# A prompt-and-decode step of a hybrid attention, recurrence and pooling network: delta-rule products joined over 64 rows, attention jobs reordered, dense side work moved

## The chip, the cores and the metric

The kernel runs on one core of a Trainium2 chip. The metric is device time in microseconds (us). The kernel before takes 3009.63 us, the median of 3 runs (3008.36 to 3015.21).

## What is computed

The model has two layers of width 1024. It advances a prompt of 16 + 1024 tokens and, beside it, 8 samples of 4 new tokens each (32 tokens). Layer 0 projects the normalised input and feeds two mixers: an attention over a compressed cache (8 heads, of which the kernel takes two at a time, a *pair*), and a recurrence of 8 heads with a 64x64 state each. Layer 1 pools a causal window of past rows. Each layer ends in a wide network of 4096 units. Cut to the parts that the change touches:

```python
def step(S, inp):                      # the recurrence ("delta rule"), per token and head
    r, w, k, v, a, b = inp
    sa = einsum('...vk,...k->...v', S, a)              # what is removed
    S = S * w + sa (x) b + v (x) k                     # decay, removal, new value x key
    return S, einsum('...vk,...k->...v', S, r)         # output
...
x = x + mixer(rms_norm(x, g_mix_pre))
x = x + rms_norm(square(relu(rms_norm(x, g_ffn_pre) @ w_up)) @ w_down, g_ffn_post)
...
new pool state of the samples = last 15 rows of (old rows, new rows), 8 samples x 15 rows x 1024
```

Outputs are the new activations, the new caches and states; `pool_s` is the last line.

## The kernel before, in words

All tensors are float32. Large products go as three passes over a high and a low part of each operand (`three_passes`, L239: high x high, high x low, low x high); a high part is called a *head* (rounded by ScalarE, ACT), the low part a *tail* (made by VectorE, DVE, or GpSimd, POOL). Five stages follow each other, each a block of its own that ends before the next starts: project, recurrence, prompt attention, sample attention, dense.

**Project** (L244 on; 0 to 258 us). 20 slabs of weights by three tiles of 358 tokens. SyncE (SP) issues in this order: slab 0, tiles 0, 1, 2 of the input (`x_tile`), slab 1, constants, further slabs. ACT's order at the start is `head(0), x_heads(0), x_heads(1), head(1), x_heads(2)`, L382 to L386; a tile's `x_heads` (L347) makes eight heads, and DVE the tail of each (L412). POOL makes a slab's tail (L400) after its head.

**Recurrence** (L494 on; 272 to 733 us). Eight full turns of 128 tokens and a last turn (number `B_FULL`) for the rest and the samples. A turn holds four chunks j of 32 tokens, on 32 partitions each (`row(j)`). PE inverts the chunk systems (L689 to L709), makes the removed part (L728, copied by ACT to `wg`, L985) and the transfer matrices (L745, by DVE to `TT`), and then joins all (L755 to L781):

- `step_inside` (L749 to L755) adds into each chunk's state key x value and removal vector x removed part: two products over 32 rows per chunk and head, 64 in a turn;
- `y_inside` (L757 to L765) does the same for the outputs, with the masked products `MK` and `MB`: 64 more;
- `step(j)` (L767 to L775) adds the transfer of the old state, chunk after chunk, each waiting for the copy of the chunk's state before (ACT L995); `y_state(j)` (L777 to L782) reads each old state.

A float32 product is two matrix instructions in the trace. PE's order in a turn is written by hand (L799 to L813):

```python
step_inside((0, 1))
step(0)
step_inside((2, 3))
...
y_inside((0, 1))
step(1)
y_inside((2, 3))
y_state(0); step(2); y_state(1); y_state(2); step(3)
```

SP is idle in this stage: at its start it loads constants and, in 1 MB, the samples' states into `S_s` (L582), all counted by `rw_loaded` (64). `S_s` and `eyes_s` are used by the samples alone, after turn 8.

**Prompt attention** (L1396 on; 733 to 1053 us). Four pairs of heads with N = 18 steps each; a step makes the scores of one block for one head, their softmax, transposes (`flip`, L1540) and values (L1553, L1555). Nine *jobs* (`JOBS`, L164) make the projections of the next pair: one `rest` (the 48 columns behind the first 1024), four `q` (queries; six matrix products of 512 columns, L1366), two `k`, two `v`. They run in steps 0, 1, 2, 3, 4, 6, 8, 10, 12 of the pair before (`JOB_AT`), are copied out of bank 7 by ACT (`evacuate`, L1592 on), and a step later DVE turns the positions (`rotate`, L1685 to L1687, three operations for a `q` job).

**Dense** (L2166 on; 1258 to 3011 us). The work is cut into slots of one slab each; 24 slots of output projection come first (L2442), then layer 0 and layer 1, each with tiles 0 and 1 together (64 slabs of some 8.2 us) and then tile 2 alone (64 slabs of some 4 us). Side work is placed by the offset o of a slot from the end of the products it follows: normalisations (`sums`, ACT `root`, DVE `invert` at L2676, PE `spread` at L2372), adds (L2683, L2692), tails (L2705), pooling. `spread(FFN0(t))` stands at o == 7 (L2397). The tails of layer 1's input, `tails(1, t, ...)`, stand at o = 25 to 28 (L2812), two chunks of 1024/8 channels in each slot. SP's queue holds the loads of the slabs (L2316), the saves of finished split slabs (L2302), and, at slab 23 of layer 1, the stores of `pool_p` and `pool_s` (L2333 to L2336); `pool_s` is written straight out of the tile `full`, whose rows of 15 values (60 bytes) stand apart.

## Time and profile before

| | us |
|---|---|
| median of 3 runs | 3009.63 |
| profiled execution, its own time | 3012.79 |
| its span | 3011.1 |
| TensorE (PE) busy | 2809.7 (93%) |
| VectorE (DVE) busy | 1397.8 (46%) |
| ScalarE (ACT) busy | 882.0 (29%) |
| GpSimd (POOL) busy | 433.3 (14%) |

The span runs from the first to the last instruction; 1.7 us of the execution's own time lie around it. Busy times overlap between engines. PE is the engine with the least idle time, so a stage's length is PE's busy time plus PE's waits; how fast PE's busy time goes is set by the granted clock, of which the rows show two levels, 1.00 (2.4 GHz) and 0.50 (1.2 GHz); values between are mixtures over time. A bracket such as `[13.42 <-DVE ds_y L2844]` is an engine's idle time ahead of an instruction and what ended it.

### The profile page before, as it was taken

The numbers are of one execution on the slowest core, as the hardware profiler recorded it, in microseconds if no ns is written. First come the engines' busy times: TensorE is split into PE (matmuls) and PEld (weight loads), VectorE is DVE, ScalarE is ACT, GpSimd is POOL, SyncE is SP. The second block draws the span as 40 slices with busy tenths as digits, with TensorE's granted clock in tenths as the row PEclk, the third lists the DMA queues.
The fourth block names the chain that finished last, engine by engine and source line by source line (L and its number), as shares of the span: only waits on it lengthen the run. The fifth ranks groups of instructions, "written<-read, shape, count | busy, mean of one in ns | idle before, by whom it ended". The sixth has DMA issues, their size and how long they took to land.

```text
span 3011.1 us, 64886 instructions
## 1 busy us (share of the span) xinstructions
PE 2809.7 (93%) x28245; PEld 2557.5 (85%) x28245; DVE 1397.8 (46%) x2580; ACT 882.0 (29%) x1740; POOL 433.3 (14%) x538
## 2 busy tenths in 40 slices
PE   8998888789999889899999999999999899999998
PEld 8997667676666666699999999989899899999998
DVE  3565445545555443345443444454545454443323
ACT  3102333332344343354222222121222232221111
POOL 1132222220000043230000000222211010001111
PEclk9998777776889889899999999999999999999999
DMA  3111000002000076345555565767665965556876
GB/s 125 42 43 46 4 4 4 4 4 71 10 10 1 1 229 217 122 143 191 192 194 202 197 203 194 246 209 239 210 204 194 124 213 195 195 205 243 271 258 209
DMA packets 114893, 426.47 MB, mean 142 GB/s; under 512 B 29553, under 2 KB 52498, under 8 KB 81202
## 3 DMA queue, kind: packets, MB, share of 16 engines
q1 hardware_dynamic: 88498, 264.82, 28.1%
q0 software_dynamic: 26112, 157.50, 15.5%
q8 instruction: 223, 3.65, 0.5%
q14 instruction: 60, 0.49, 0.1%
HBM read 280.61 MB, written 141.66 MB: 140 GB/s over the span
## 4 chain that ended last, share of the span: by engine, by line
PE 52%; DVE 2%; DMA 1%; issue 1%; ACT 1%; SPq 0%; POOL 0%; DVEq 0%; POOLq 0%
PE ps L239 47%; PE ps L2442 3%; PE ps L2382 1%; PE ps L2372 1%; DMA ds_split<-split_slabs 1%; DMA ds_raw<-w_mlp_dram 0%; PE ps L2362 0%; SPq L2302 0%; DVE ds_y L2683 0%; DVE ds_x L2692 0%; DMA ds_third<-split_slabs 0%; DVE ds_h L2705 0%; ACT ds_split L2497 0%; DVE ds_y L2844 0%; DVE ds_split L2671 0%
## 5 line engine op out<-in xcount | busy, mean ns | idle before, releaser
L239 PE MATMUL ps<-ds_h,ds_split 128*128 128x358 f32 (+1 forms) x4080 | 687.6, 328 | 13.9 <-DVE ds_y L2844 13.4
L239 PE MATMUL ps<-ds_u,ds_split 128*128 128x358 f32 (+1 forms) x4104 | 688.9, 328 | 11.1 <-DVE ds_y L2844 6.3
L239 PEld LDWEIGHTS ps<-ds_h,ds_split 128*128 128x128 f32 x4080 | 675.7, 190 | 17.8 <-DVE ds_split L2671 13.7
L239 PEld LDWEIGHTS ps<-ds_u,ds_split 128*128 128x128 f32 x4104 | 676.3, 189 | 16.2 <-issue 9.7
L2844 DVE TENSOR_TENSOR ds_y<-ds_y,ps 128x358 f32<-128x358 f32 (+1 forms) x336 | 173.2, 525 | 305.8 <-PE ps L239 305.4
L2611 ACT ACTIVATE ds_rl<-ds_rl 128x358 f32<-128x358 f32 (+1 forms) x192 | 96.6, 503 | 691.5 <-DVE ds_rl L2838 691.5
L2497 ACT CAST ds_split<-ds_raw 128x1024 fp32r<-128x1024 f32 x151 | 158.2, 1048 | 405.8 <-PE ps L239 255.6
L2838 DVE SCALAR_TENSOR_TENSOR ds_rl<-ps,ds_rstd 128x358 f32<-128x358 f32 (+1 forms) x192 | 101.6, 529 | 363.5 <-PE ps L239 358.7
L2671 DVE TENSOR_TENSOR ds_split<-ds_raw,ds_split 128x1024 fp32r<-128x1024 f32 x151 | 184.9, 1225 | 153.0 <-ACT ds_split L2497 153.0
L239 PE MATMUL ps<-h,in_split 128*128 128x358 f32 (+1 forms) x1440 | 240.9, 328 | 13.5 <-DVE h L412 13.5
L239 PEld LDWEIGHTS ps<-h,in_split 128*128 128x128 f32 x1440 | 236.6, 189 | 15.2 <-issue 11.6
L2849 DVE TENSOR_TENSOR ds_u<-ds_rl,ds_u 128x358 fp32r<-128x358 f32 (+1 forms) x192 | 101.3, 528 | 112.6 <-ACT ds_u L2613 112.6
L2648 POOL DMA_DIRECT2D ds_third<-split_slabs x43 | 23.1, 536 | 895.1 <-DMA split_slabs<-ds_split 763.7
L1830 POOL DMA_DIRECT2D sa_C<-pool_dram x128 | 68.9, 539 | 447.8 <-issue 442.9
L2442 PE MATMUL ps<-ds_zh,ds_split 128*128 128x358 f32 (+1 forms) x384 | 100.8, 340 | 0.9 <-PEq L1832 0.9
L2613 ACT CAST ds_u<-ds_rl 128x358 fp32r<-128x358 f32 (+1 forms) x192 | 94.4, 492 | 6.1
L1965 DVE COPY z<-ps 128x512 f32<-128x512 f32 (+1 forms) x80 | 50.9, 638 | 97.2 <-PE ps L1865 96.9
L239 PE MATMUL ps<-ds_h,ds_third 128*128 128x356 f32 x528 | 90.4, 326 | 2.6 <-DMA ds_third<-split_slabs 2.6
L239 PE MATMUL ps<-ds_u,ds_third 128*128 128x356 f32 x504 | 87.9, 330 | 3.6 <-DVE ds_rl L2838 2.9
L1865 PEld LDWEIGHTS ps<-const,sa_C 128*128 128x128 f32 x576 | 64.1, 144 | 31.6 <-issue 24.6
L239 PEld LDWEIGHTS ps<-ds_h,ds_third 128*128 128x128 f32 x528 | 86.4, 188 | 3.6 <-DMA ds_third<-split_slabs 3.2
L239 PEld LDWEIGHTS ps<-ds_u,ds_third 128*128 128x128 f32 x504 | 83.2, 191 | 5.6 <-DVE ds_rl L2838 3.1
(376 smaller groups left out, 3782.7 us busy)
## 6 DMA issues: line engine op xcount, KB each, us to landing
split_slabs<-ds_split SPq DMA_DIRECT2D x128, 1024.0 KB, 4.8
ds_split<-split_slabs POOLq DMA_DIRECT2D x85, 1024.0 KB, 5.1
ds_raw<-w_mlp_dram SPq DMA_DIRECT2D x128, 512.0 KB, 5.7
ds_third<-split_slabs POOLq DMA_DIRECT2D x43, 1024.0 KB, 5.1
sa_C<-pool_dram SPq DMA_DIRECT2D x128, 144.0 KB, 3.2
sa_C<-pool_dram POOLq DMA_DIRECT2D x128, 144.0 KB, 3.2
ds_raw<-w_out_dram SPq DMA_DIRECT2D x24, 512.0 KB, 3.5
in_raw<-w_in_dram SPq DMA_DIRECT2D x20, 512.0 KB, 3.5
```

The source lines that it names most:

```text
L239: last = self.nc.tensor.matmul(out, w[:, a, k, m], rhs[:, b, rk, at:at + c], start=(start and n == 0), stop=(stop and n == 2))
L1830: engine.dma_start(C[:, t % SLOTS, j:j + 1, :], io["pool"][bass.ds(page, 1)].rearrange("a p m -> p a m")).then_inc(pages_in[lane][t % SLOT ...
L1865: last = nc.tensor.transpose(ps[:, bank, q * P:q * P + P], rows_in[:, n * P:n * P + P], ident)
L1965: last = copy(cT[:, t % 2, w.start:w.stop, :], ps[:, bank, 0:len(w) * P].rearrange("p (n c) -> p n c", n=len(w)))
L2442: end = mm(ps[:, slot % 2, 0:wide(t)], split[slot % 2][:, a, k, :], by, start=(k == 0 and n == 0), stop=(k == KC - 1 and n == 2))
L2497: nc.scalar.copy(to[:, 0, :, :], raws[m % 2][:, :, :]).then_inc(g["slab_heads"].sem, 1)
L2611: nc.scalar.activation(rl[:, e % 2, 0:wide(n)], rl[:, e % 2, 0:wide(n)], ACT.Square).then_inc(g["u_squared"].sem, 1)
L2613: nc.scalar.copy(u[:, 0, r, u_cols(n)], rl[:, e % 2, 0:wide(n)]).then_inc(g["u_head"].sem, 1)
L2671: tt(to[:, 1, :, :], raws[m % 2][:, :, :], to[:, 0, :, :].bitcast(F32), ALU.subtract).then_inc(g["slab_tails"].sem, 1)
L2838: stt(out=rl[:, e % 2, 0:c], in0=ps[:, bank, 0:c], scalar=0.0, in1=rstd[:, cols(n)], op0=ALU.max, op1=ALU.mult).then_inc(g["emptied"].sem, 1)
L2844: tt(y[:, m, cols(n)], y[:, m, cols(n)], ps[:, bank, 0:c], ALU.add).then_inc(g["emptied"].sem, 1)
L2849: tt(u[:, 1, r, u_cols(n)], rl[:, e % 2, 0:wide(n)], u[:, 0, r, u_cols(n)].bitcast(F32), ALU.subtract).then_inc(g["u_tail"].sem, 1)
```

## The change

- Project: tile 0 of the input is loaded as two halves (channels 0 to 3 and 4 to 7) with a counter each, and `x_heads(2)` is moved ahead of `head(1)` on ACT.
- Recurrence, full turns: in `step_inside` and `y_inside` the two products over 32 rows become one over 64. Their operands are stacked: `KB` holds keys and removal vectors, `VW` values and the negated removed part, `MKB` the two masked products. The stacks lie in `S_s` and `eyes_s`. SP fills them by 20 transfers per turn inside the chip's SBUF memory; the removed part is written by ACT in four extra operations, and its copies to `wg` are halved in width. PE makes all four chunks' `step_inside` first, waits for their end, and only then `step(0)`; it also waits for `y_inside` before `y_state(0)`. The samples' states are loaded after the last full turn's `y_inside`.
- Attention: the order of the jobs is `q, q, q, q, rest, k, k, v, v` and their places relative to the boundary of the pairs are -3, -2, -1, 1, 2, 4, 6, 8, 10, so three `q` jobs of the next-but-one pair come at the end of a pair. For pair 1 the first three fall into step 0. ACT waits for the last scores (first job) and for the last values (`rest`) of the pair before.
- Dense: `spread(FFN0(t))` at o == 8; `tails(1, t, ...)` at o = 28, 27, 28 on for t = 0, 1, 2; ACT copies the samples' 15 rows to a dense place (`kept_rows`, in `ext[2]`), SP waits for that and stores `pool_p` and `pool_s` at slab 25 instead of 23.

```diff
-                    x_tile(0)
+                    for ks, arrived in ((slice(0, KC // 2), x_in[0]), (slice(KC // 2, KC), x_rest)):
+                        sp.dma_start(x0[:, ks, 0:CTILES[0][1]], io["xc"][:, ks, 0:CTILES[0][1]]).then_inc(arrived.sem, 16)
...
                     x_heads(1)
+                    x_heads(2)
                     head(1)
-                    x_heads(2)
...
+            VW, KB = S_s[:, 0:2, :, :], S_s[:, 2:4, :, :]
+            MKB = eyes_s[:, 0, :, :].rearrange("k h (n t) -> k n h t", n=2)
...
+                    def stack(to, of, name, swapped):
+
+                        for j in range(4):
+                            at = row(j ^ 1 if swapped else j)
+                            sp.dma_start(to[at, j % 2], of[row(j)]).then_inc(g[name].sem, 16)
+
+                    for i in range(B_FULL):
+                        if i:
+                            sp.wait_ge(g["y_inside"].sem, g["y_inside"].at(i))
+                        sp.wait_ge(g["mb"].sem, g["mb"].at(i + 1))
+                        stack(MKB, MB[:, :, :, 1, :].rearrange("s e p t -> s (e p) t"), "grams_stacked", False)
+                        sp.wait_ge(g["turned_out"].sem, g["turned_out"].at(4 * i + 1))
+                        stack(VW, vt, "values_stacked", True)
+                        sp.wait_ge(g["turned_out"].sem, g["turned_out"].at(4 * i + 4))
+                        stack(KB, kt, "keys_stacked", True)
+                        stack(KB, bt, "keys_stacked", False)
+                        sp.wait_ge(g["mk"].sem, g["mk"].at(i + 1))
+                        stack(MKB, MK[:, :, :, 1, :].rearrange("s e p t -> s (e p) t"), "grams_stacked", True)
+                    sp.wait_ge(g["y_inside"].sem, g["y_inside"].at(B_FULL))
+                    sp.dma_start(S_s[:, :, :, :], io["state"]).then_inc(g["s_loaded"].sem, 16)
...
+                                        if i < B_FULL:
+                                            end = mm(to, KB[both_rows(j), j % 2, h, :], VW[both_rows(j), j % 2, h, :], start=(p == 0), stop=False)
+                                            continue
...
+                                        if i < B_FULL:
+                                            end = mm(to, MKB[both_rows(j), j % 2, PAIRS * e + p, :], VW[both_rows(j), j % 2, h, :], start=(p == 0), stop=False)
+                                            continue
...
-                        step_inside((0, 1))
+                        pe.wait_ge(g["keys_stacked"].sem, g["keys_stacked"].at(128 * i + 128))
+                        pe.wait_ge(g["values_stacked"].sem, g["values_stacked"].at(64 * i + 64))
+                        wait("removed_out", i)
+                        step_inside((0, 1, 2, 3))
+                        wait("step_inside", i)
                         step(0)
-                        step_inside((2, 3))
                         wait("rhat", i)
+                        pe.wait_ge(g["grams_stacked"].sem, g["grams_stacked"].at(128 * i + 128))
                         y_inside((0, 1))
                         step(1)
                         y_inside((2, 3))
+                        wait("y_inside", i)
                         y_state(0)
...
+                        if i < B_FULL:
+                            for j in range(4):
+                                removed = ps[row(j), 6:8, :].rearrange("t e (p c) -> t e p c", p=PAIRS)[:, :, :, 0:HD]
+                                end = nc.scalar.mul(VW[row(j), j % 2, :, :].rearrange("t (p e) v -> t e p v", e=2), removed, -1.0)
+                            end.then_inc(g["removed_out"].sem, 1)
                         wait("gate_prod", i)
...
-        JOB_AT = dict(zip((0, 1, 2, 3, 4, 6, 8, 10, 12), range(NJ)))
+            for n, o in enumerate((-3, -2, -1, 1, 2, 4, 6, 8, 10)):
+                at = max(N * (p - 1) + o, 0)
+                JOB_AT.setdefault(at, []).append((p, n))
...
                         if n == 0 and p >= 2:
                             act.wait_ge(g["q_left"].sem, g["q_left"].at(p - 1))
+                            act.wait_ge(g["scores"].sem, g["scores"].at(N * (p - 1)))
+                        if what == "rest" and p >= 2:
+                            act.wait_ge(g["values"].sem, g["values"].at(NB * (p - 1)))
...
+        TAILS_AT = {0: 28, 1: 27, 2: 28}
...
+        kept_rows = ext[2][:, :, 0:DB * KEPT]
...
-                        if i == FIRST[1, 0] + 23:
+                        if i == FIRST[1, 0] + 25:
                             sp.wait_ge(g["h_one"].sem, g["h_one"].at(3 * KC))
                             sp.dma_start(io["pool_p"], ext[2][:, :, own[2]:own[2] + KEPT]).then_inc(g["pool_out"].sem, 16)
-                            sp.dma_start(io["pool_s"], full[:, :, :, DS:KEPT + DS]).then_inc(g["pool_out"].sem, 16)
+                            sp.wait_ge(g["rows_kept"].sem, g["rows_kept"].at(1))
+                            sp.dma_start(io["pool_s"].rearrange("p k b t -> p k (b t)"), kept_rows).then_inc(g["pool_out"].sem, 16)
...
-                            elif o == 7:
+                            elif o == 8:
                                 spread(FFN0(t))
...
+                                if (t, o) == (2, 21):
+                                    act.wait_ge(g["pooled"].sem, g["pooled"].at(12))
+                                    nc.scalar.copy(kept_rows.rearrange("p k (b t) -> p k b t", b=DB), full[:, :, :, DS:KEPT + DS]).then_inc(g["rows_kept"].sem, 1)
...
-                            if 25 <= o < 29:
-                                tails(1, t, range(2 * (o - 25), 2 * (o - 25) + 2))
+                            late = o - TAILS_AT[t]
+                            if 0 <= late < 4:
+                                tails(1, t, range(2 * late, 2 * late + 2))
```

## Rows read from the trace of the kernel before

**Rows 1.** The page: PE's granted clock in 40 equal slices of the span, in tenths.

```profile
PEclk9998777776889889899999999999999999999999
```

**Rows 2.** Windows by stage: window, length, busy by engine, clock, DMA share, GB/s.

```profile
0.00:258.00 258.00, 244.54 (x1764) 241.56 (x1765) 125.55 (x234) 50.32 (x66) 56.37 (x24) 1.00 0.19 63
272.00:733.00 461.00, 382.60 (x11712) 308.36 (x11712) 232.42 (x437) 162.31 (x365) 117.46 (x130) 0.71 0.05 15
733.00:1053.00 320.00, 286.42 (x1918) 204.19 (x1919) 168.25 (x441) 132.68 (x381) 0.00 (x0) 0.89 0.04 14
1258.00:3011.00 1753.00, 1701.33 (x10728) 1670.69 (x10728) 780.89 (x1297) 460.46 (x754) 190.55 (x256) 0.98 0.64 205
```

**Rows 3.** What PE waited for in the dense stage: total us, times, longest.

```profile
PE ps L239 <- DVE ds_y L2844: 20.5, 12, 13.4
PE ps L2372 <- DVE ds_r L2676: 8.0, 3, 3.4
PE ps L239 <- DVE ds_rl L2838: 5.7, 2, 2.9
```

**Rows 4.** Timeline of the project stage's start: start, length, engine, line, operation.

```profile
7.43 2.34 POOL L400 TENSOR_TENSOR in_split<-in_raw,in_split 128x1024 fp32r<-128x1024 f32 x1 [6.84 <-ACT in_split L341]
10.19 7.87 ACT L347 ACTIVATE h<-z,vec 128x358 fp32r<-128x358 f32 x16 [2.84 <-DMA z<-xc_dram]
11.63 9.85 PE L239 MATMUL ps<-h,in_split 128*128 128x358 f32 x48 [11.63 <-DVE h L412]
19.38 1.05 ACT L341 CAST in_split<-in_raw 128x1024 fp32r<-128x1024 f32 x1 [1.32 <-DMA in_raw<-w_in_dram]
23.31 8.18 PE L239 MATMUL ps<-h,in_split 128*128 128x356 f32 x48 [1.82 <-DVE h L412]
```

**Rows 5.** PE by line in the joining part of turn 3, 463.1 to 473.4 us.

```profile
L755 PE MATMUL ps<-rw_vt,rw_kt 32*64 32x64 f32 x64 | 2.4, 224 | 0.8 <-issue 0.8
L763 PE MATMUL ps<-rw_vt,rw_MK 32*32 32x64 f32 x64 | 2.3, 218 | 0.6 <-issue 0.6
```

**Rows 6.** Windows of that part: `step_inside` with step(0), `y_inside` with step(1), the rest (columns: window, length, PE busy, clock, DMA share, GB/s).

```profile
463.15:467.18 4.03, 3.20 (x175) 1.00 0.02 4
467.11:470.71 3.60, 3.02 (x151) 1.00 0.02 5
470.70:473.33 2.63, 2.63 (x83) 1.00 0.03 6
```

**Rows 7.** ACT in turn 3: the last copies ahead of that part.

```profile
459.93 0.60 ACT L985 ACTIVATE rw_wg<-ps 128x512 f32<-128x512 f32 x1 [0.67 <-PE ps L728]
461.99 0.58 ACT L989 COPY rw_gate<-ps 128x512 f32<-128x512 f32 x1 [1.47 <-PE ps L636]
```

**Rows 8.** DVE in turn 3: the last input of a stack.

```profile
434.60 0.69 DVE L1165 TENSOR_TENSOR rw_MK<-ps,const 128x512 f32<-128x512 f32 x1 [2.39 <-PE ps L652]
```

**Rows 9.** Attention, boundary of pairs 1 and 2: PE's longest wait, window (as rows 2).

```profile
PE ps L1555 <- ACT z L1640: 2.5, 1, 2.5
904.00:931.00 27.00, 19.81 (x104) 14.80 (x104) 10.47 (x29) 8.24 (x28) 0.00 (x0) 0.75 0.00 1
```

**Rows 10.** Dense, window around the first stall of a normalisation (columns as rows 6).

```profile
1330.00:1341.00 11.00, 7.62 (x32) 0.69 0.37 126
```

**Rows 11.** Dense, 1940 to 2195 us: DVE's tails by line; window of a stall.

```profile
L2705 DVE SCALAR_TENSOR_TENSOR ds_h<-ds_x,vec,ds_h 128x358 fp32r<-128x358 f32 x16 | 12.1, 795 | 0.0
2022.60:2033.00 10.40, 7.32 (x27) 0.67 0.59 201
```

**Rows 12.** Dense, 2365 to 2415 us: store, SP, PE, window (as rows 6).

```profile
pool_s_dram<-ds_full SPq DMA_DIRECT2D x1, 480.0 KB, 38.0
2371.61 21.67 SPq L2302 DMA_DIRECT2D split_slabs<-ds_split  x1
2411.03 5.21 PE L239 MATMUL ps<-ds_h,ds_split 128*128 128x358 f32 x19 [13.42 <-DVE ds_y L2844]
2401.40:2415.05 13.65, 4.02 (x14) 0.50 0.89 296
```

More of the change, by code:

```diff
@@ L161 @@
 DenseRoom = collections.namedtuple("DenseRoom", "h sq u wp rl zl zh x y raws split third rstd r4 carry sa sbb ext wa wb full")
-JOBS = [("rest", 0, 0)] + [("q", e, half) for e in range(2) for half in range(2)] + [("k", 0, 0), ("k", 0, 1), ("v", 0, 0), ("v", 0, 1)]
+JOBS = [("q", e, half) for e in range(2) for half in range(2)] + [("rest", 0, 0), ("k", 0, 0), ("k", 0, 1), ("v", 0, 0), ("v", 0, 1)]
 NJ, EARLY_JOBS = len(JOBS), 3
@@ L484, in project @@
                 one.passed(16 * NZ // 2)
-            for one in x_in:
+            for one in (*x_in, x_rest):
                 one.passed(16)
@@ L525, in rr, with both_rows @@
             return slice(HD * e, HD * e + HD)
+        def both_rows(j):
+            return slice(HD * (j // 2), HD * (j // 2) + HD)
         with ExitStack() as ctx:
@@ L581, in _ @@
                 def _(sp):
-                    for to, of in ((g2[:, :, :], "g2"), (lnw[:, :], "lnw"), (lnb[:, :], "lnb"), (S_s[:, :, :, :], "state")):
+                    for to, of in ((g2[:, :, :], "g2"), (lnw[:, :], "lnw"), (lnb[:, :], "lnb")):
                         sp.dma_start(to, io[of]).then_inc(g["rw_loaded"].sem, 16)
@@ L749, in step_inside @@
                             for p in range(PAIRS):
-                                for n in range(2):
-                                    for j in js:
-                                        for e in range(2):
-                                            h = 2 * p + e
-                                            of, by = ((kt[row(j), h, :], vt[row(j), h, :]), (bt[row(j), h, :], wg[row(j), e, p, 0:HD]))[n]
-                                            mm(ps[rr(e), 4 + j, HD * p:HD * p + HD], of, by, start=(p == 0 and n == 0), stop=False)
+                                for j in js:
+                                    for e in range(2):
+                                        h, to = 2 * p + e, ps[rr(e), 4 + j, HD * p:HD * p + HD]
+                                        if i < B_FULL:
+                                            end = mm(to, KB[both_rows(j), j % 2, h, :], VW[both_rows(j), j % 2, h, :], start=(p == 0), stop=False)
+                                            continue
+                                        mm(to, kt[row(j), h, :], vt[row(j), h, :], start=(p == 0), stop=False)
+                                        mm(to, bt[row(j), h, :], wg[row(j), e, p, 0:HD], start=False, stop=False)
+                            if i < B_FULL:
+                                end.then_inc(g["step_inside"].sem, 1)
                         def y_inside(pairs):
@@ L1401, in prompt_attention @@
         WIDE, NARROW = range(2)
-        JOB_AT = dict(zip((0, 1, 2, 3, 4, 6, 8, 10, 12), range(NJ)))
-        ROTATE_AT = {s + 1: n for s, n in JOB_AT.items() if JOBS[n][0] in ("rest", "q")}
+        JOB_AT, ROTATE_AT, LEFT_AT = {}, {}, {}
+        for p in range(1, PAIRS):
+            for n, o in enumerate((-3, -2, -1, 1, 2, 4, 6, 8, 10)):
+                at = max(N * (p - 1) + o, 0)
+                JOB_AT.setdefault(at, []).append((p, n))
+                if JOBS[n][0] in ("rest", "q"):
+                    ROTATE_AT.setdefault(at + 1, []).append((p, n))
+                if JOBS[n][0] == "rest":
+                    LEFT_AT[at + 2] = p
         def unit(u):
@@ L1570, in _ @@
                                 scores(u)
-                        if s // N + 1 < PAIRS and s % N in JOB_AT:
-                            project(s // N + 1, JOB_AT[s % N])
+                        for job in JOB_AT.get(s, ()):
+                            project(*job)
                 @block.scalar
@@ L1744, in _ @@
                             neg_max(s + 2)
-                        if s // N + 1 < PAIRS and s % N in ROTATE_AT:
-                            rotate(s // N + 1, ROTATE_AT[s % N])
+                        for job in ROTATE_AT.get(s, ()):
+                            rotate(*job)
                     chain.close()
```

44 lines of the change are left out of this document (26 added, 18 removed).

## The prediction, made before the changed kernel ran

> **What bounds the kernel now.** First the clock line of the page [rows 1]: it lies at 0.9 or above except over slices 4 to 14, so there are two regions to look at, one where PE's rate is low and one where only its waits count. Then the windows by stage [rows 2]: PE's busy time is 244.5 of 258 us in project, 382.6 of 461 in the recurrence, 286.4 of 320 in prompt attention and 1701.3 of 1753 in dense. PE is the bound everywhere; a stage's excess is PE's idle time (14, 78, 34 and 52 us) and what the half clock costs (mean granted clock 0.71 in the recurrence, 0.89 in attention, 0.98 in dense). The stages are closed off from each other, so savings of different stages add. Third, PE's waits in dense [rows 3]: some 34 us of the 52 stand in three rows, and all come through DVE; one of them is a single wait of 13.4. The change reaches the project start, the recurrence, the attention's boundaries and those three rows.
>
> The sum is made against the profiled execution, 3012.79 us, which is 3.2 above the median of 3009.63.
>
> **A. Project start.** PE starts at 11.63 and again at 23.31, after 1.82 idle [rows 4]. ACT makes 16 heads in 7.87 (0.49 each) from 10.19, when tile 0 has landed. With tile 0 in two halves the first heads can begin some 2 us earlier, but PE also needs the tail of slab 0, which POOL ends at 7.43+2.34 = 9.77: PE gains 1.8 there at most, and then is paced by tile 1. The part that stays: tile 2's heads begin when ACT is free at about 18.1 instead of 20.4, and slab 1's head (1.05) and tail (2.34) come after them: 18.1 + 8 x 0.49 + 1.05 + 2.34 = 25.4 for the first product with slab 1, where before 24 instructions of tile 2 ran first from 23.31 and ended near 27.4. **-2 us**, between -4 (both gains kept) and 0 (slab 1 late). The extra DMA issue on SP lies ahead of tile 1 and costs its landing about half a microsecond at the edge, inside these bounds.
>
> **B. Recurrence, eight turns.** Turn 3 at full clock: `step_inside` with step(0) takes 4.03, `y_inside` with step(1) 3.60, the rest 2.63 [rows 6]. The first two hold 128 records each of the halved products and 16 of a step, and a stall of 0.8 and 0.6 in which PE waits for nothing shown [rows 5]. What is left, 4.03 - 0.8 - 0.7 = 2.5 and 3.60 - 0.6 - 0.5 = 2.5, is 20 ns a record (0.7 and 0.5 for the steps' records by the rate of the third window). Afterwards there are 64 records in each place. Their price isn't in the trace: from below, the 20 ns that the joined records would need if only issuing counts (64 x 20 = 1.3, or less, as four tiles may overlap better); from above the 2.63/83 = 32 ns of the third window, where products over 64 rows use two tiles (64 x 32 = 2.0). So 0.5 to 1.2 is saved in each place, and the 1.4 of stalls goes in part or in whole, since half the instructions are left. Against it stand two new waits for the end of a group of PE's own, about 0.2 each (my estimate, no row shows one). Per turn: -0.6 to -3.4. I take -2.4, nearer the gain because the issue rate explains why eight tiles and sixteen tiles (L755, L763) both run at 20 ns: **-19 us** over eight turns.
>
> Other work of B: SP issues 20 transfers a turn; it has nothing else to do in this stage. The last input of a stack is ready at 434.60+0.69 = 435.3 [rows 8] and PE needs the stacks at 463.15; 20 issues of half a microsecond and a landing of some microseconds leave over 10 us, so I cost them at nothing; that cover is gone if they land 15 us late. ACT: `wg` is halved and four operations of at most 0.60 are added [rows 7]: 459.93 + 0.4 + 2.4 = 462.7, where the gate's copy ended at 462.57 before; PE ends the products ahead at about 463.15, so this costs 0 to 0.5 a turn, and ACT's later copies are not on the chain. The samples' states are loaded after turn 8's `y_inside`, about 35 us before the samples use them, hidden. A change of clock is not excluded: the mean is 0.71, so half-speed time is frequent, and shorter busy stretches may move it either way, by up to 1 us a turn. Range for B: -32 to +5.
>
> **C. Attention.** At a boundary of two pairs PE is busy 19.81 of 27.0 us with a mean clock of 0.75, with one wait of 2.5 for ACT's output copy as the longest [rows 9]; I take the boundary of pairs 0 and 1 as alike. A mean of 0.75 is 13.5 us at half speed; at full speed its busy part, 13.5 x 0.73 = 9.9, would take 4.9 less. So 7.2 idle and 4.9 of clock are to be had per boundary. Three `q` jobs of the next-but-one pair come into this stretch (some 2.8 us of products each at full clock) and fill the idle time, and are missing after it. But each brings three DVE operations (L1685 to L1687) ahead of the late transposes, so I leave two waits of the size of the longest, 5 of the 7.2. -2.2 - 4 = about -6 per boundary, at two boundaries (the last pair has no successor), and +2 at the stage's start, where three jobs share bank 7 in step 0 and wait for its copies. **-10 us**; from -20 (all idle time filled, clock high) to +4 (the rotations cost what the jobs fill).
>
> **D1. `spread` a slot later.** The wait for `ds_r` is 8.0 us in three [rows 3], of which two of 3.4 belong to `spread(FFN0(t))`, t = 0 and 1: DVE's inversion is queued behind a slab's tail, which waits for ACT's head. Behind the first, the window shows a mean clock of 0.69 over 11 us [rows 10]: 0.31 x 2 x 11 = 6.8 us at half speed, about 3 lost. 2 x (3.4 + 3) = 12.8. One slot later the inversion is done 0.7 us after that tail, well inside a product of 4 us. What is late next is the output's last add of the second tile, about 0.5. **-11.5 us**, from -13 to -6.
>
> **D2. Tails later.** While a tile of layer 0 is finished in slabs of 4 us, DVE makes adds, two tails (0.76 each, L2705) and its slab work, and falls behind, so PE waits: two waits for `ds_rl` (5.7) and two of the twelve for `ds_y` (about 5) [rows 3], with windows of 10.4 us at a mean of 0.67 [rows 11], 6.9 us at half speed each, some 3 lost per tile. 10.7 + 6 = 16.7 to be had. A slab of some 4.1 and a wait of 2.3 to 2.9 make a DVE loop of about 6.6; two tails less leave 5.0, still over 4.1: some 0.9 for two or three slabs stays per tile, and part of the low clock with it; the tails then fall into slots where adds are over. **-9 us**, from -14 to -3.
>
> **D3. `pool_s`.** The store in 60-byte runs took 38.0 us; SP's next issue stood 21.67 us; PE stood 13.42 until 2411.03, and the window from 2401.4 shows clock 0.50 with 4.02 busy, 2 us lost [rows 12]: 15.4 in all. Afterwards there are an eighth of the packets: 38.0/8 = 4.8 us as an estimate. ACT's copy of 960 elements, some 1 us by its cast of 1024, is not on the chain. But SP stands at slab 25's place until that copy, at about 2400, and what is queued behind it is the load of slab 26: it lands near 2413 to 2416 with the stores beside it, and head and tail add 2.2, where PE wants it at 2414. A wait of 1.5 to 4.5 takes the place of the old one. **-11 us**, from -15.4 to -3.
>
> The Trainium skill, "DMA: Bandwidth & Descriptors", Specifications, says that a transfer below 512 bytes is done as read-modify-write and loses line rate; the new runs are 480 bytes. Read strictly, the store would stay as slow per byte and D3 would be near 0; the trace shows only the 60-byte case, 38.0 us.
>
> **Sum**: -2 - 19 - 10 - 11.5 - 9 - 11 = -62.5; 3012.8 - 62.5 = 2950.3 in a profiled execution, and 3.2 less, **2947 us**, as the median.
>
> **Rivals.**
> - *Joining gains nothing.* The joined products use four tiles where eight or sixteen ran beside each other, and each record takes twice as long. For it: L774 and L781 on two tiles run at 32 ns. Against it: sixteen tiles are no faster than eight in the trace. B falls to about -2 (part of the stalls): 2964. Chance 0.19. The Trainium skill, "TensorEngine Tiling (Array Packing)", Tiling Modes, counts 8 tiles of 32x64, 16 of 32x32 and 4 of 64x64, each on its own; by that rule this rival would hold, but L755 and L763 at 20 ns each do not show the doubling between 8 and 16.
> - *The attention's gaps move.* DVE's rotations delay the transposes as much as the jobs fill: C is 0, 2957. For it: the waits at the boundary are on copies by ACT and DVE, not on products. Chance 0.14.
> - *The dense waits come back elsewhere.* SP held for the copy, and the store slow in itself: D3 -2, D2 -4: 2947 + 9 + 5 = 2961. Chance 0.12.
> - *More than forecast.* All stalls of B go and the clock stays high at the boundaries: B -28, C -17: 2931. Chance 0.16.
> - *Slower: the stacks come late.* The transfers within the chip land after PE needs them. The slack is 463 - 441 (last issue) - a few us of landing = 15 to 20 us; it decides from there on, and outweighs all the rest when each of eight turns loses 62.5/8 = 7.8 us, that is, when a landing takes 25 to 30 us. Against it: 480 KB in 60-byte runs, far smaller than any run here, took 38.0 [rows 12], and a turn's stacks are 20 pieces of 32 to 64 KB. Chance 0.06, half of it slower, half near no change.
>
> **How the numbers follow.** The forecast itself has 0.33. The range leaves out most of the slow rival and the tails of the others: 2915 (B and C at their best together) to 2978 (two of the first three rivals together). 0.2% is 6 us, about what a measurement of this kernel can tell. All cases but the last end faster: 0.94, of which I give 0.01 to combined misses that end within 0.2%; with the last rival's halves that makes faster 0.93, within 0.2% 0.04, slower 0.03.
>
> **What would show it.** A: PE's second wait gone, first product with slab 1 near 25.5. B: 64 records where 128 were in turn 3's windows, each window about 1.2 shorter, no wait on the new counters over 0.5; turn periods some 2.4 shorter. A wait of PE for a DMA into `S_s` would show the slow rival. C: shorter boundaries, clock over 0.85 there. D1: no wait for `ds_r` over 0.7. D2: waits for `ds_rl` under 1. D3: one wait of 1.5 to 4.5 at slab 26. The prediction is wrong if the recurrence shortens by under 8 us or over 30, or if the three dense waits are still there.

## The result and the profile after

The changed kernel takes 2932.01 us, the median of 3 runs (2929.12 to 2933.04), against 3009.63: a ratio of 0.9735, 95% interval 0.9713 to 0.9757. That is 77.6 us less; 62.5 were forecast, and the time lies inside the range of 2915 to 2978. In the profiled executions the span went from 3011.1 to 2930.0, 81.1 less, and it is this difference that the traces can divide.

The page of the changed kernel: span, PE's granted clock.

```profile
span 2930.0 us, 63076 instructions
PE 2756.5 (94%) x27221; PEld 2506.8 (86%) x27221; DVE 1395.2 (48%) x2580; ACT 897.3 (31%) x1773; POOL 432.8 (15%) x538
PEclk9998788766999799899999999999999999999999
```

The windows by stage of the changed kernel, cut at the same places of the work as [rows 2] (columns as there).

```profile
0.00:255.70 255.70, 244.37 (x1764) 241.68 (x1765) 125.38 (x234) 50.50 (x66) 56.39 (x24) 1.00 0.19 64
269.70:696.70 427.00, 349.32 (x10674) 275.41 (x10674) 230.98 (x437) 176.78 (x397) 116.89 (x130) 0.75 0.14 35
696.70:1008.60 311.90, 278.59 (x1918) 197.07 (x1919) 167.94 (x441) 132.25 (x381) 0.00 (x0) 0.92 0.05 15
1213.80:2930.00 1716.20, 1688.42 (x10728) 1658.74 (x10728) 780.04 (x1297) 461.42 (x755) 190.47 (x256) 0.99 0.62 210
```

Project lost 2.3 us, the recurrence 34.0, attention 8.1, dense 36.8. In the recurrence the trace holds 1038 matrix records less (the edit takes out 128 a turn, 1024 in all), and PE's mean clock rose from 0.71 to 0.75.

What PE still waits for in the dense stage, against [rows 3]: the waits for `ds_r` of 3.4 are gone, so is the 13.4.

```profile
PE ps L239 <- DVE ds_y L2911: 7.8, 11, 3.7
PE ps L239 <- DMA ds_split<-split_slabs: 2.1, 4, 1.3
PE ps L2435 <- DVE ds_r L2742: 1.3, 1, 1.3
PE ps L239 <- DVE ds_rl L2905: 0.9, 2, 0.5
```

The dense stage has the same 10728 matrix records in both kernels, so the two traces can be compared record by record. The lead of the changed kernel, counted from the stage's first record, is 0.9 us at 1320 us (time of before), 13.1 from 1395 to 1900, 18.7 at 2100, 20.2 from 2195 to 2390, 35.7 at 2420 and 36.2 at 3000. So D1 brought 12.2, D2 5.6 and 1.5, D3 15.5.

The project stage's start after, against [rows 4]: ACT's heads begin at 7.55 and PE runs 72 records in one piece from 10.34; slab 1's first product is at 24.90, forecast 25.4.

```profile
7.55 4.05 ACT L352 ACTIVATE h<-z,vec 128x358 fp32r<-128x358 f32 x8 [0.16 <-DMA z<-xc_dram]
10.34 13.57 PE L239 MATMUL ps<-h,in_split 128*128 128x358 f32 x72 [10.34 <-DVE h L417]
24.90 4.22 PE L239 MATMUL ps<-h,in_split 128*128 128x358 f32 x24 [0.99 <-POOL in_split L405]
```

In the recurrence, call the stretch from a turn's first inside product to the end of its last step the joining part. Over the eight full turns the joining parts add up to 99.6 us before and 63.5 after; the parts ahead of them to 249.4 and 253.2. Three turns of the kernel before (turns 2, 3, 4; columns: window, length, PE busy, clock, DMA share, GB/s):

```profile
414.50:427.90 13.40, 11.64 (x397) 0.75 0.02 5
463.20:473.30 10.10, 8.69 (x393) 1.00 0.02 5
507.00:520.10 13.10, 11.45 (x394) 0.74 0.02 5
```

The same three turns of the changed kernel:

```profile
404.40:412.50 8.10, 6.85 (x244) 1.00 0.02 4
447.90:455.60 7.70, 6.99 (x251) 1.00 0.02 4
489.50:498.60 9.10, 6.93 (x248) 1.00 0.01 4
```

This is the main reading. Before, six of the eight joining parts had a mean clock of 0.72 to 0.75 and took 12.4 to 13.4 us; only turns 3 and 5 stayed at full clock, with 10.2 and 11.1. After, all eight are at 1.00. The forecast was priced in turn 3.

All eight at 1.00 is the best case of the changed kernel. Nine traces have its recurrence: its own two executions and seven of the experiments below, which leave this stage as it is. In them the joining parts add up to 63.5 to 66.5 us, and the clock fell in none, one or two of the eight, 13 times in 72 parts. Of the kernel before there is one trace. Turns 3 and 4 of the second execution of the changed kernel:

```profile
441.30:448.90 7.60, 6.72 (x249) 1.00 0.02 4
482.30:491.90 9.60, 8.00 (x245) 0.82 0.02 3
```

PE by line in turn 3 of the changed kernel, against [rows 5]:

```profile
L797 PE MATMUL ps<-rw_S_s,rw_eyes_s 64*32 64x64 f32 x64 | 1.6, 220 | 0.4 <-DVE rw_KR L1243 0.3 <-issue 0.2
L784 PE MATMUL ps<-rw_S_s 64*64 64x64 f32 x64 | 1.2, 222 | 0.0
```

The 64 joined records of L784 take 1.2 us, 19 ns each: the rate of the 32-row records before. From start to start it is 15.7 ns in L784, against 16.0 and 14.7 in L755 and L763 before (stalls left out). Nowhere in the stage does PE wait for a DMA.

The issue of the store of the samples' rows after, against [rows 12] (KB, us to landing): it lands in 4.6 us, and no wait of PE follows.

```profile
pool_s_dram<-ds_ext SPq DMA_DIRECT2D x1, 480.0 KB, 4.6
```

### The profile page after: what moved, and what is told of

Its sections match the earlier page's. It is cut to its first block, busy times and chain, and to the rows that moved or that the text cites. A ratio compares the mean times of both kernels' runs of the same rounds, so it can differ in the third digit from the quotient of the medians.

```text
span 2930.0 us, 63076 instructions
## 1 busy us (share of the span) xinstructions
PE 2756.5 (94%) x27221; PEld 2506.8 (86%) x27221; DVE 1395.2 (48%) x2580; ACT 897.3 (31%) x1773; POOL 432.8 (15%) x538
## 4 chain that ended last, share of the span: by engine, by line
PE 54%; DVE 2%; DMA 1%; ACT 1%; issue 1%; POOL 0%; DVEq 0%; POOLq 0%
PE ps L239 49%; PE ps L2505 3%; PE ps L2445 1%; DMA ds_split<-split_slabs 1%; PE ps L2435 1%; PE ps L2425 0%; DVE ds_y L2749 0%; DVE ds_x L2758 0%; DMA ds_third<-split_slabs 0%; DVE ds_y L2911 0%; ACT ds_h L2589 0%; ACT ds_rl L2677 0%; DVE ds_rl L2905 0%; ACT ds_u L2679 0%; DVE ds_u L2916 0%
## 5 line engine op out<-in xcount | busy, mean ns | idle before, releaser
L239 PEld LDWEIGHTS ps<-ds_u,ds_split 128*128 128x128 f32 x4104 | 674.8, 189 | 14.7 <-issue 9.7
L239 PE MATMUL ps<-h,in_split 128*128 128x358 f32 (+1 forms) x1440 | 240.6, 328 | 11.3 <-DVE h L417 10.3
L1583 PE MATMUL ps<-pa_KT,pa_QT 96*128 96x512 f32 (+3 forms) x160 | 68.5, 539 | 18.4 <-DVE pa_PT_wide L1760 11.9
```

The lines of the kernel that those rows point to most:

```text
L239: last = self.nc.tensor.matmul(out, w[:, a, k, m], rhs[:, b, rk, at:at + c], start=(start and n == 0), stop=(stop and n == 2))
L1583: mm(to[0:n, at:at + c], q, keys[:, FIRST + at:FIRST + at + c], start=True, stop=True)
```

## The experiments

All are edits of the changed kernel, whose median was 2932.0 and, in a later set, 2930.0 us. The sets ran on three chips, on which the kernel before took 3007.8 to 3015.1 us, so differences of a few us between times of different sets say nothing by themselves; the traces of single stages agree better. "Joining parts" is the sum over the eight turns.

### The products go back to 32 rows

```diff
-    end = mm(to, KB[both_rows(j), j % 2, h, :], VW[both_rows(j), j % 2, h, :], ...)
+    for n in range(2): ... end = mm(to, of, by, start=(p == 0 and n == 0), stop=False)   # as before, 32 rows
```

> The products inside the chunks go back to 32 rows (128 records in each of the two places instead of 64); the order of the changed kernel, its stacks, its waits and ACT's extra writes stay. Measured so far: the joining parts of the eight turns (first inside product to end of the last step) add up to 99.4 us before, with a mean clock near 0.74 in six of the eight, and to 63.5 us after, with a clock of 1.00 in all. Theory (the number of records pays, and with fewer of them the clock no longer falls in this part): the sum goes back to 95 to 101 us, the clock to near 0.75 in most turns, the time to about 2932 + 34 = 2966 us. Rival (the order pays: all chunks' products first, then the steps): the sum stays under 75 us and the time within 10 us of 2932.

Measured: 2962.63 us (ratio to before 0.983 to 0.987), joining parts 94.6. (ACT's copy to `wg` is at full width again, which the 32-row products need.) The order of the products isn't what pays: with it alone 30 us of the gain are gone. The clock fell in five of the eight parts, fewer than in the kernel before. Turns 2, 3 and 6:

```profile
408.20:420.90 12.70, 10.75 (x370) 0.73 0.02 4
455.50:468.30 12.80, 10.69 (x370) 0.73 0.02 4
598.60:609.50 10.90, 8.43 (x381) 1.00 0.02 5
```

### The joined products in the old order

```diff
-    step_inside((0, 1, 2, 3)); wait("step_inside", i); step(0)
+    step_inside((0, 1)); wait("step_inside", i); step(0); step_inside((2, 3))
```

> The joined products of 64 rows in the order of before: chunks 0 and 1, step(0), then chunks 2 and 3. Theory (records pay, not order): the joining parts add up to 62 to 67 us, the time is 2930 to 2936 us. Rival (the order pays): more than half of the 36 us of the joining parts comes back, time above 2948 us.

Measured: 2933.4 us, joining parts 66.9. As the theory has it: the parts are within half a microsecond of the 63.5 to 66.5 of the changed kernel's order, and the clock fell in two of eight, which happens with that order too.

### Each joined product twice

```diff
+    mm(to, KB[both_rows(j), j % 2, h, :], VW[both_rows(j), j % 2, h, :], start=(p == 0), stop=False)
     end = mm(to, KB[both_rows(j), j % 2, h, :], VW[both_rows(j), j % 2, h, :], start=False, stop=False)   # likewise with MKB
```

> Each joined product is issued twice (the inside contributions are counted twice in the state and the output), so there are 128 records again in each place, but over 64 rows. It separates the number of records from the rows of a tile and shows the clock's part. At full clock the second copies cost 2 x 64 x 20 ns = 2.5 us a turn, 20 us in all. Theory (records and clock): the clock falls again inside the joining part of most turns, the parts add up to 95 us or more, the time is 2960 to 2968 us. Rival (what keeps the clock up is the 64-row tile, not the number): the clock stays at 1.00 there, the parts add up to 63.5 + 20 = 83 us, the time is 2950 to 2955 us.

Measured: 2962.79 us, joining parts 91.0, and the clock is 1.00 in all eight. Turns 2, 3 and 4:

```profile
407.40:419.60 12.20, 9.82 (x374) 1.00 0.02 5
454.80:465.60 10.80, 9.88 (x376) 1.00 0.02 5
499.40:511.20 11.80, 9.89 (x378) 1.00 0.02 4
```

The time lies in the theory's range, but half of the theory fell. The number of records costs what it should and more: 91.0 - 63.5 = 27.5 us for 8 x 128 further records, 27 ns each, in which repeated products on one tile and longer stalls are included. But neither their number nor the length of the part was enough to bring the clock down: these parts are as long as the full-clock ones before, and in this trace none fell.

### A pause in the joining part

What is left for the clock is either the 32-row products or PE's stalls. The rows put most of these stalls down to "issue", which by itself says only that PE waited for nothing that the profile shows. The DMA queue of instructions (q8) tells what it was: the recurrence of the fourteen traces has 256 such stalls of 0.7 us or more, and 255 of them end 1.15 to 1.65 us behind the end of a 16 KB packet of that queue (the pauses of the last run below, which wait for something else, end 0.2 to 3.9 us behind one). Joining takes out 128 matrix records and 128 weight loads a turn, and about one such packet a turn with them. From the first turn's start to the end of the eighth joining part, before and after (packets, MB, share of 16 engines):

```profile
q8 instruction: 84, 1.38, 1.6%
q8 instruction: 76, 1.25, 1.7%
```

With the 32-row products, and with the joined ones issued twice, it is 83 and 84. So fewer records mean fewer of these waits.

Turn by turn, in all of these kernels, a fall comes within 1.6 us of such a stall: before, stalls of 0.9 to 1.8 in the six turns with a fall, 0.83 and 0.73 for the first stall in the two without. (Stalls of 1.3 and 1.4 without a fall occur too, as in the run just told.) In the nine traces with the changed kernel's recurrence 22 of 72 joining parts have an idle stretch of PE of 1.3 us or more; the clock fell in 13 of these and in none of the other 50. With 32-row products in the same order seven of eight parts have one, and five fell. For like stretches the shares are thus alike, and what joining changed is how often such a stretch occurs. The last run puts a pause there.

```diff
     wait("step_inside", i)
+    pe.wait_ge(g["paused"].sem, g["paused"].at(2 * i + 2))   # ACT: two copies of 128 x 512, one after the other
     step(0)
```

> The changed kernel with a pause put into each joining part: behind the inside products of the state PE waits, before step(0), until ACT has made two copies of 512 elements that nothing uses (0.6 us each, about 1.5 us of pause with the waits). In the runs so far the clock fell in a joining part just behind a stall of PE of 0.8 to 2.0 us in which it waited for instructions: in six of eight turns before, in five of eight with 32-row products in the new order, in none or up to two of eight with joined products, whose stalls are fewer and shorter; it stayed up in all eight with the joined products issued twice. Theory (the stall brings the fall, whatever the products are): the clock falls behind the pause in five turns or more, the joining parts grow from 63.5 to 86 us or more (8 x 1.5 of pause, and some 2 us of half clock in most turns), the time is 2950 to 2960 us. Rival (the 32-row products bring it): the clock is 1.00 in six turns or more, the parts add up to 75 to 79 us, the time is 2941 to 2946 us.

Measured: 2944.53 us (2938.42 to 2948.92), joining parts 76.1 in the profiled execution, which was the fastest of the four: the rival's numbers. But the clock fell in four parts, which is neither side's. Turns 3 and 4, and what PE waited for in turn 4 (the wait before L811 is the pause):

```profile
446.70:454.60 7.90, 6.40 (x242) 1.00 0.02 4
488.00:500.10 12.10, 8.75 (x244) 0.72 0.01 3
```

```profile
PE ps L784 <- issue: 1.8, 1, 1.8
PE ps L811 <- issue: 1.4, 1, 1.4
```

Of the five turns with the pause alone one fell (turn 6); of the three in which PE had a stall of 1.55 to 1.84 for instructions besides, all fell. A single pause of 1.4 us is thus not enough as a rule, and a longer stall or two idle stretches close together went with a fall each time. But turns 2 and 4, two of these three, also fell in seven and five of the nine traces without a pause, so what the pause added there isn't shown. In turn 4 the fall began at the end of the first stall, before the pause. With 32-row products such stalls ahead of the inside products are longer in all (13.7 us in the stage in the first experiment, 4.5 in the changed kernel), but a part of their own in the clock isn't excluded. What exactly decides stays open.

### Attention: the jobs at their old places

```diff
-    for n, o in enumerate((-3, -2, -1, 1, 2, 4, 6, 8, 10)):
+    for n, o in enumerate((0, 1, 2, 3, 4, 6, 8, 10, 12)):
```

> The changed kernel with the attention's jobs at the places of before (offsets 0, 1, 2, 3, 4, 6, 8, 10, 12 from the boundary), in the new order of the jobs. From the first score to the end of the stage it took 303.8 us before and 295.7 after. Theory (the three jobs ahead of the boundary fill PE's idle time there): the stage goes back to 302 to 305 us, the time to 2938 to 2942 us. Rival (the gain is another phase of the clock, not the places): the stage stays under 299 us, the time within 3 us of 2932.

Measured: 2936.85 us; from the first score to the end of the stage 301.6 us. Of the 8.1 us of the change 5.9 come from the places, so the theory holds with a somewhat smaller size; the other 2.2 weren't taken apart. The stretch is steady: 294.9 to 295.8 us in the nine traces that have the changed kernel's attention. The changed kernel and this one:

```profile
711.20:1006.90 295.70, 264.63 (x1836) 186.87 (x1836) 154.03 (x421) 121.58 (x358) 0.00 (x0) 0.91 0.02 8
713.80:1015.40 301.60, 271.67 (x1837) 191.34 (x1837) 154.36 (x421) 122.12 (x359) 0.00 (x0) 0.88 0.02 7
```

### Attention: the rotations later, and the late copy first

```diff
-    ROTATE_AT.setdefault(at + 1, []).append((p, n))
+    ROTATE_AT.setdefault(N * (p - 1) + 2 + n, []).append((p, n))
```

> The changed kernel with DVE's rotations of the early jobs moved behind the boundary, to the steps 2 to 6 of the pair (their result is needed some 12 steps later). Waits of 1.92, 2.08, 1.92 and 3.55 us stand at the two boundaries after the change. Theory (the rotations, three DVE operations each, stand ahead of the late transposes): these waits go to under 0.7 each, 6 to 10 us less, the time is 2921 to 2927 us. Rival (the waits are the transposes' own chain of PE, DVE and ACT): the waits stay or move by a step, the time is within 3 us of 2932.

Measured: 2933.86 us, no gain; from the first score to the end of the stage 297.6 us, nearly 2 longer than in the changed kernel. PE's waits at the first boundary, in the changed kernel and then with the rotations moved:

```profile
805.10 2.34 PE L1583 MATMUL ps<-pa_KT,pa_QT 96*128 96x512 f32 x4 [1.92 <-DVE pa_PT_wide L1760]
813.46 1.19 PE L1583 MATMUL ps<-pa_KT,pa_QT 96*128 96x512 f32 x1 [2.08 <-DVE pa_PT_wide L1760]
```

```profile
804.14 1.53 PE L1583 MATMUL ps<-pa_KT,pa_QT 96*128 96x512 f32 x4 [1.28 <-DVE pa_PT_wide L1760]
810.28 2.35 PE L1583 MATMUL ps<-pa_KT,pa_QT 96*128 96x512 f32 x3 [2.57 <-DVE pa_PT_wide L1760]
```

The first wait shrank by the rotation's share, the second grew. Behind both stands the chain of maximum, exponent, normalisation and copy of one block (1.11, 1.02, 0.69 and 0.68 us ahead of the wait of 2.57); the rotations filled DVE's time in it. The step of the forecast that put the two left-over waits down to the rotations was wrong in its cause, though not in its size. The next edit swaps the last two links of that chain:

```diff
-    normalise(s + 1) ; flip_late(s)
+    flip_late(s) ; normalise(s + 1)
```

> The changed kernel with DVE's late transposed copy of a step put ahead of the normalisation of the next block (0.76 us), in all steps of the attention. With the rotations gone, 1.28 and 2.57 us of waits were left at a boundary, behind exponent, normalisation and copy. Theory (the normalisation stands ahead of the copy that PE waits for): each of these waits and those of the boundaries shrinks by 0.5 to 0.8, in all 4 to 8 us less, and waits for the normalised block (6.5 us before) grow by under 2: 2925 to 2929 us. Rival (the normalisation is as urgent as the copy, since PE's next transposes wait for it): the waits change sides, within 3 us of 2932.

Measured: 2933.28 us. The waits changed sides, as the rival says: PE's waits for the late copy fell from 11.9 to 7.2 us, those for normalised blocks (two rows each) grew from 7.3 to 12.9. On the whole the swap costs: the stretch from the first score to the end of the stage took 301.2 us, 5.4 more than in the changed kernel, which the times alone hide. The waits after the swap, and the window of that stretch:

```profile
PE ps L1598 <- DVE pa_E_wide L1787: 8.5, 7, 2.8
PE ps L1583 <- DVE pa_PT_wide L1760: 7.2, 4, 2.8
PE ps L1598 <- DVE pa_E_narrow L1787: 4.4, 6, 0.9
```

```profile
701.60:1002.80 301.20, 267.73 (x1836) 188.86 (x1837) 153.12 (x421) 121.24 (x359) 0.00 (x0) 0.91 0.02 7
```

### Dense: the samples' rows in 60-byte runs at the new place

```diff
-    sp.dma_start(io["pool_s"].rearrange("p k b t -> p k (b t)"), kept_rows)
+    sp.dma_start(io["pool_s"], full[:, :, :, DS:KEPT + DS])
```

> The changed kernel with the samples' rows stored straight out of their tile in runs of 60 bytes again, at the new place (slab 25, behind the wait for ACT's copy). The store of the dense rows landed in 4.6 us, the one of before in 38.0. Theory (the run length, through the store's own time and SP's blocked queue): it lands in over 30 us, SP's next issue is held 15 us or more, PE stands 10 to 18 us some slabs later, the time is 2942 to 2952 us. Rival (the place: two slabs later the loads that PE needs have been issued): PE stands under 3 us, the time is under 2936 us.

Measured: 2961.62 us. The store lands in 32.7 us, SP's next issue is held 20.15, and PE stands 25.08 us, nearly twice the 13.42 of [rows 12] and more than the 10 to 18 expected. SP's issue and PE's wait in this kernel:

```profile
2336.83 20.15 SPq L2364 DMA_DIRECT2D split_slabs<-ds_split  x1
2374.65 5.52 PE L239 MATMUL ps<-ds_h,ds_split 128*128 128x358 f32 x24 [25.08 <-DVE ds_split L2737]
```

So the run length carries D3. The new place by itself is worse than the old one: SP is held until ACT's copy, then the long store begins, and the load behind it is issued only at 2357.02.

### Dense: the inversion first

```diff
-    elif o == 8: spread(FFN0(t))                      # and invert(FFN0(t)) behind tail(slot + 2)
+    elif o == 7: spread(FFN0(t))                      # and invert(FFN0(t)) ahead of it
```

> The changed kernel with the spread of the first normalisation at o = 7 again, and DVE's inversion put ahead of the slab's tail in the same slot. Before, PE stood 3.38 and 3.37 us there; after the change it doesn't. Theory (the inversion was queued behind the tail, which waits for ACT's head, which waits for the slot's product): without the tail ahead of it the inversion ends near 1.6 us after PE is ready, so each wait is 1.3 to 2.0 us and the clock may fall behind it: time 2935 to 2941 us. Rival (the inversion waits for ACT's root or DVE's other work, not for the tail): 3.4 us each and the clock falls as before, time 2943 us or more.

Measured: 2935.34 us. PE waits 1.58 us for tile 0 and 0.52 for tile 1, and the clock stays up behind both, where it fell behind 3.4 before. Counted record by record, this kernel's lead at 1395 us is 11.3, 1.8 less than the changed kernel's.

```profile
1286.49 1.12 PE L2435 MATMUL ps<-ds_r,late_const 128*128 128x90 f32 x8 [1.58 <-DVE ds_r L2742]
```

### Dense: the tails of tile 1 a slot later, and all together

```diff
-    TAILS_AT = {0: 28, 1: 27, 2: 28}
+    TAILS_AT = {0: 28, 1: 28, 2: 28}
```

> The changed kernel with the tails of tile 1 a slot later (o = 28, as for the tiles 0 and 2, instead of 27). A wait of 3.72 us stands at 2113.8 us after the change, followed by half the clock for 6.83 us, where the first two tails meet DVE's last adds; for tile 0, whose tails are at 28, it is 2.02 us without a fall of the clock. Theory (the tails ahead of the adds' end make the difference): the wait falls to about 2.0, the clock doesn't fall, and the last tails, then in the first slot of layer 1, are not waited for: 3 to 5 us less, 2926 to 2930 us. Rival (the wait moves to the start of layer 1, where PE needs the last tails): within 2 us of 2932.

Measured: 2926.95 us (ratio to before 0.9713 to 0.9740). The wait went from 3.72 to 2.04, and nothing new stands at the start of layer 1; a fall of the clock of 3.41 us is still behind it, against the expectation. (In the run with three edits below, where the same wait is 2.02, there is none.)

```profile
2107.53 2.89 PE L239 MATMUL ps<-ds_u,ds_split 128*128 128x356 f32 x11 [2.04 <-DVE ds_y L2911]
```

> The changed kernel as it is, beside the three others on the same chip: 2928 to 2935 us; the difference to it is what counts for them.

Measured: 2929.99 us (2928.17 to 2933.74; ratio to before 0.9724 to 0.9751). The later tails are 3.0 us better by the medians, with intervals that overlap: the fastest version of this study. The trace shows the gain (a lead of 23.6 us at 2195, against 20.1 and 20.2 in the two traces of the changed kernel); the times alone don't prove it.

> Three edits on the changed kernel together: the tails of tile 1 at o = 28, the late copy ahead of the normalisation, and the rotations of the early jobs at the steps 2 to 6 (alone, that gave 2933.9 us, no gain). If each holds, 3 to 5 and 4 to 8 us and a further 2 to 4 where the rotations stood ahead of the copy: 2918 to 2925 us. Rival (attention's waits only change sides): 2927 us or more.

Measured: 2936.16 us (2929.73 to 2939.97), no gain. The attention's two edits don't pay together either: from the first score to the end of the stage this kernel takes 301.9 us, 6 more than the changed kernel.

## Why the prediction was right, and where its terms were off

**A**, -2 forecast, -2.3 measured; by its own steps (25.4 forecast for slab 1's product, 24.90 measured). No experiment takes its two edits apart.

**B**, -19 forecast, -34.0 measured: the one large miss. It lies outside B's own range of -32 to +5 and past the prediction's sign of being wrong, a recurrence shorter by over 30 us. (By its own terms, 3.4 of records and stalls and 1 of clock a turn, that range would have reached -35.) The step that failed is the price per turn. It was taken from turn 3 at full clock, where it holds (2.4 forecast, 10.2 - 7.7 = 2.5 measured), and the clock was put into the range as "up to 1 us a turn" either way. The price of the records at full clock was nearly right: the joining parts that stayed at 1.00 without joining (turns 3 and 5 before, three turns of the first experiment) take 10.2 to 11.5, about 10.8; eight of them are 87, so the records gave 87 - 63.5 = 23 us. The other 99.6 - 87 = 13 came from falls of the clock in six of eight turns; where one or two falls are left, the parts add up to as much as 66.5, and that share is up to 3 smaller. In D1, D2 and D3 a stall was priced with the half clock behind it; here the two stalls of 0.8 and 0.6 were priced with their own length alone. The two new waits, 0.2 each by an estimate without a row, are small as assumed: in turn 3 the first record behind each starts 0.29 and 0.31 us after the last one ahead of it. Of the rest, the parts ahead of the joining grew by 3.8, the stretches between the turns by 0.9, and the last turn with the samples took 2.7 less. The parts ahead lie between 242.7 and 255.2 in the thirteen traces of kernels with stacks, against 249.4 before, so the 3.8 is scatter, and SP's transfers show no cost there; a kernel with every stack made twice, meant to test this, gave no time.

The hidden work was hidden: no wait for the stacks, the gate's copy ends at 447.75, just ahead of the first joined product at 447.94. The rival that joining gains nothing fell: 19 ns a record on four tiles (L784), 20 on eight or sixteen. The Trainium skill, "TensorEngine Tiling (Array Packing)", Tiling Modes, gives the count of tiles that work on their own; by that count alone, as the prediction reads it, the joined products would have been slower each, and the trace doesn't agree (19 ns against 20). The rival of late stacks never came near.

**C**, -10 forecast, -8.1 measured. Two waits remained at each boundary, as forecast: 1.92 and 2.08, 1.92 and 3.55. Their cause was another one, the softmax chain of a block. The sign "clock over 0.85 at the boundaries" came at the second (0.94), not at the first (0.79).

**D1**, -11.5 forecast, -12.2 measured, with the queue behind the tail as its cause: the inversion put ahead of the tail halves the first wait.

**D2**, -9 forecast, -7.1 measured: 5.6 at tile 0, but 1.5 at tile 1, whose tails begin at o = 27, in the slot of the last adds. The forecast took both tiles as alike.

**D3**, -11 forecast, -15.5 measured. The step that failed is the wait at slab 26: SP was held until 2335.92 as foreseen, but the loads issued then were in time. The store took 4.6 us against an estimate of 4.8. The Trainium skill, "DMA: Bandwidth & Descriptors", Specifications, puts the loss of line rate below 512 bytes. 480-byte runs lie below that and moved 480 KB in 4.6 us, 107 GB/s, where 60-byte runs took 32.7 to 38.0. So the store isn't as slow per byte as before, which was the prediction's strict reading of the page. The single packets show no step at 512 bytes either: the store's 1024 packets of 480 bytes took 26 ns at the median (18.5 bytes per ns), the 128 of another store, of 540 bytes, 28 ns (19.3), and packets of 8192 bytes 325 ns (25.2). The trace of before has the 540-byte store too, so the 60-byte case was not all that it showed.

The sum: 81.1 in the profiled executions against 62.5. B was 15 and D3 4.5 too small, C and D2 together 4 too large, A and D1 1 too small; the other 2 lie in no term (0.9 of them at the start of the dense stage).

The median is 1 us from that of the rival "more than forecast" (2931). That agreement is luck: the rival had B at -28, C at -17 and D3 as forecast. The lower end of the range, 2915, isn't what its reason gives either: B and C at their best together are 2947 - 13 - 10 = 2924. The measured time lies above both.

## What to carry to other kernels

Where the clock isn't steady, price an edit in several turns of a loop, not in one: the turn at full clock hid 13 of the recurrence's 34 us. Read the same stage in several executions too: one trace had no fall of the clock where others had two. Price a stall together with the half clock behind it, on the path of small products too, and count instructions as well as their time: PE also waits for them. And the store in runs of 60 bytes cost most through the queue that it held, so the copy that makes the runs dense paid for itself, and moving the store alone made it worse.

## What the runs showed of the hardware

- At full clock, the joined records of L784 go at 19 ns each on four tiles, those over 32 rows at 20 ns on eight or sixteen: the number of tiles made no difference to the rate.
- PE's stalls of 0.7 us or more that the profile puts down to "issue" in the recurrence ended 1.15 to 1.65 us behind the end of a 16 KB packet of the instruction queue, 255 times in 256.
- In the joining parts PE's clock fell in six of eight turns before, and in none to two of eight, 13 of 72, with the changed kernel's recurrence. The falls came close behind stalls of PE, and not behind each: with the changed recurrence 13 of the 22 parts with an idle stretch of 1.3 us or more fell. A single pause of 1.4 us went with one once in five. In dense, the two waits of 3.4 before and the eleven of 3.7 at tile 1's tails in as many traces were each followed by a fall, one of 1.58 wasn't, and those of 2.02 to 2.04 were in 6 cases of 15.
- 480 KB to memory took 38.0 or 32.7 us in 60-byte runs and 4.6 us in 480-byte runs, and the former held the next issue of the same queue for 21.67 and 20.15 us. Packets of 480 and 540 bytes to memory went at 18.5 and 19.3 bytes per ns.
